# Hybrid encoder layer on eight cores: rotary tables of groups 1 to 3 sent behind the second x group, scores begun without the last rotary pair, value units sooner

## The chip, the cores and the metric

The kernel runs on the 8 NeuronCores of one Trainium2 chip. Each core computes one of the 8 batch entries by itself; nothing is exchanged between cores. A core has TensorE (PE, matrix products), VectorE (DVE), ScalarE (ACT), GpSimd (POOL) and SyncE (SP), each with its own instruction queue, and 16 transfer (DMA) engines that all queues share. SyncE, ScalarE and GpSimd issue transfers. The metric is the device time of one execution in microseconds (us), set by the slowest core.

## The reference

One encoder layer with `D_MODEL = 1024` and 2048 tokens per core: a mixer with two attention kinds on one input projection, then cross-attention into 256 memory tokens, then a squared-ReLU MLP, each with a layer norm. The change touches only the opening of the mixer:

```python
def rope(x, positions):          # d = 64, angles of 32 frequencies per token
    x1, x2 = xf[..., : d // 2], xf[..., d // 2:]
    return jnp.concatenate([x1 * cos - x2 * sin, x2 * cos + x1 * sin], axis=-1)

h = x @ w_in
qa, ka, va, qb, kb, vb = jnp.split(h, np.cumsum(IN_SPLITS)[:-1], axis=-1)
qa = rope(qa.reshape(B, S, N_HEADS_DIFF, 2, HEAD_DIM), positions)
ka = rope(ka.reshape(B, S, N_HEADS_DIFF, 2, HEAD_DIM), positions)
ya = diff_attention(qa, ka, va, lam_vecs, lambda_init, subln_g)      # chunk-causal softmax(a) - lam * softmax(b), 4 heads
yb = chunk_rel_attention(qb, kb, vb, rel_bias)                       # own chunk and 8 before, bias, 8 heads
x = layer_norm(alpha * x + concatenate(ya, yb) @ w_o)
```

## The kernel before

The program is written engine by engine: one list `ORDER` of units fixes the work, and each engine walks through it and takes its share of every unit. Engines meet by semaphores only, so the order inside an engine never changes. The 2048 tokens are 4 groups G of 512 (16 tiles t of 128).

**Inputs.** x arrives transposed as four groups x0 to x3, weights as pieces of 1 MB (bf16) that cycle through three ring slots. GpSimd issues them in this order: w0 and x0 in four parts each, alternating, then w1 and x1 in four parts each (line 671), then w2 (line 665), x2 and x3 whole (line 673). Each is cast from f32 while it is moved. Later pieces are issued by `piece(k)` (line 649) once the last user of the ring slot has run: piece 3 (weights of the chunk-attention values, slot 0) behind value unit 15, piece 4 (slot 1) behind projection (3,3), piece 5 (slot 2) behind projection (7,3).

**Projections.** A unit ("va", t) is the value projection of tile t, ("qk", c, G) one 128-column block c of the rotated queries (c 0 to 3) or keys (c 4 to 7) for group G; each is 8 matmuls of 512 columns into one PSUM bank. The first 12 units are run as three quads of four units with four waits, one for each part of the input (line 773). Units take the 8 banks in turn, so each waits until the one 8 units before it has been emptied. ScalarE empties value units (line 1016). `heads(half, G, extra)` writes the four blocks of a half with their rotaries, and puts one unit of `extra` behind each block.

**Rotary.** The sine and cosine of all angles are computed once into `ang_s` and `ang_c`, 32 rows for each group. They are spread to four row blocks each by small transfers: 16 of the cosine by SyncE (line 594) and 16 of the sine by ScalarE (line 1024), 4 for each group. A rotary ("rot", c, G) works on blocks c and c+1: VectorE makes four products out of PSUM with the tables of G (lines 1245 to 1250), GpSimd makes a difference and a sum (lines 680, 684) into two of the 8 buffers `turned`, and SyncE and ScalarE carry the rows to their place in `QKT`, two transfers of 32 KB each for either of the two (lines 601 and 1008). ScalarE does it in `second_head(n - 1)` at the next rotary, and for the last one at ("vb", 0). There are 16 rotaries, `ROPE`; the last is (6,3), key heads 2 and 3 of the last group. A buffer is reused four rotaries later, when all four of its transfers have landed.

**Attention.** Behind the projections come three units "vb" (values of the chunk part) and then units ("A", m), scores, and ("V", m), values. The first scores wait until all rotary rows have landed (line 812). One differential head with its two query blocks has 9 units, so the third head begins at unit 18. One "fill" unit follows each pair. The exponential of unit m goes to a buffer; the first ones lie where the rotary's product buffers are. The bias table of the chunk part is prepared on VectorE at unit 96 (lines 1269 and 1271); the chunk part begins at unit 144.

Of the kernel before, what the change touches and what calls it, by code (L numbers as in the profile page):

```python
# [13 lines left out]
AF = mybir.ActivationFunctionType  # L14
# [5 lines left out]
NG = 4  # L20
# [35 lines left out]
ATT = DIFF_UNITS + CHUNK_UNITS  # L56
N_DIFF = len(DIFF_UNITS)

ROPE = [(4 * half + c, G) for p in range(2) for half in range(2) for G in (2 * p, 2 * p + 1) for c in (0, 2)]
# [22 lines left out]
def place(m):  # L82
    return m % 4 if m < N_DIFF else m % 8
# [18 lines left out]
def projection_order():  # L102
    o = [("ang",), ("sin",), ("lam", 0)]
    o += [("ld", s, j) for j in range(4) for s in ("w0", "x0")]
    o += [("ld", s, j) for s in ("w1", "x1") for j in range(4)] + [("ld", "w2", 0), ("xld", 2), ("xld", 3)]
    o += [("va", t) for t in range(4)] + [("qk", c, 0) for c in range(4)] + [("rot", c, 0) for c in (0, 2)]
    o += [("lam", 1)] + [("va", t) for t in range(4, 8)]

    def heads(half, G, extra=()):
        extra = list(extra)  # L110
        out = []
        for c in range(4 * half, 4 * half + 4):
            out.append(("qk", c, G))
            if c % 2:
                out.append(("rot", c - 1, G))
            if extra:
                out.append(extra.pop(0))
        return out

    o += heads(0, 1) + heads(1, 0) + heads(1, 1)  # L120
    o += heads(0, 2, [("va", t) for t in range(8, 12)]) + heads(0, 3, [("va", t) for t in range(12, 16)])
    o += heads(1, 2) + heads(1, 3)
    return o + [("vb", 0), ("vb", 1), ("vb", 2)]


# [15 lines left out]
def attention_order():  # L141
    fills = fill_order()
    o = [("A", 0), ("A", 1)]
    later = {}

    def values(m):
        o.append(("V", m))
        if m == 96:
            o.append(("bt",))
        if closes(m):  # L150
            kind, g, h, _ = ATT[m]
            if kind == "d" and h == 3 and DIFF_SEQ.index(g) % 2 == 1:
                long = DIFF_SEQ[DIFF_SEQ.index(g) - 1]
                apart = (1, 2, 2, 3, 4, 6, 7) if g != DIFF_SEQ[-1] else (1, 3, 4, 6, 9, 11, 12)
                for n, unit in zip(apart, (("sq", long), ("sq", g), ("rs", long, g), ("nm", long), ("nm", g), ("dt", long),
                                           ("dt", g))):
                    later.setdefault(m + n, []).append(unit)
            if kind == "c":
                later.setdefault(m + 2, []).append(("ct", g, h))
        o.extend(later.pop(m, []))  # L160

    for m in range(0, N_DIFF, 2):
        first = closes(m)
        if first:
            values(m)
        o.extend([("A", m + 2), ("A", m + 3)])
        if not first:
            values(m)
        fill = fills.pop(0) if fills else []
        if opens(m + 1):  # L170
            o.extend(fill)
            fill = []
        values(m + 1)
        o.extend(fill)
    o.append(("A", N_DIFF + 2))
    for m in range(N_DIFF, len(ATT) + 1):
        if m + 3 < len(ATT):
            o.append(("A", m + 3))
        if m > N_DIFF:
            values(m - 1)  # L180
    return o, [u for m in sorted(later) for u in later[m]]
# [141 lines left out]
def build_program():  # L323
# [23 lines left out]
    with ExitStack() as st:  # L347
# [28 lines left out]
        smallf = f32(16)  # L376
# [205 lines left out]
        def _(e):  # L582
# [6 lines left out]
            e.wait_ge(s_sin, 1)  # L589
            for g in range(NG):  # L590
                rows, cs = slice(32 * g, 32 * g + 32), slice(g * 512, (g + 1) * 512)
                for r in range(4):
                    out = slice(32 * r, 32 * r + 32)
                    e.dma_start(out=cos_t[out, cs], in_=ang_c[rows, :]).then_inc(s_cos_t[g], 16)
            for n, (c, G) in enumerate(ROPE):
                for s in range(2):
                    u = 2 * n + s
                    e.wait_ge(s_rope, u + 1)
                    for i in range(2):
                        r = 64 * i + 32 * s  # L600
                        e.dma_start(out=QKT[r:r + 32, c, G * 512:(G + 1) * 512],
                                    in_=turned[u % 8][32 * i:32 * i + 32, :]).then_inc(s_turned[u % 8], 16)
            e.dma_start(out=BT, in_=bt_d.rearrange("h p j -> p h j")).then_inc(s_btin, 16)
            e.dma_start(out=btc_all, in_=btc_d).then_inc(s_btcin, 16)
# [132 lines left out]
        def _(e):  # L737
# [40 lines left out]
            for it in ORDER:  # L778
# [28 lines left out]
                elif k == "A":  # L807
                    m = it[1]
                    kind, g, h, i = ATT[m]
                    if m == 0:  # L810
                        for i in range(8):
                            e.wait_ge(s_turned[i], 256)
                        e.wait_ge(s_ones, 2)
                    if m == N_DIFF:
                        emptied(e, *[u for u in ORDER if u[0] == "qk" and u[1] >= 8])
                    b = claim(it)
# [171 lines left out]
        def _(e):  # L988
# [12 lines left out]
            def second_head(n):  # L1001
                c, G = ROPE[n]
                for s in range(2):
                    u = 2 * n + s
                    e.wait_ge(s_rope, u + 1)
                    for i in range(2):
                        r = 64 * i + 32 * s
                        e.dma_start(out=QKT[r:r + 32, c + 1, G * 512:(G + 1) * 512],  # L1008
                                    in_=turned[u % 8][64 + 32 * i:96 + 32 * i, :]).then_inc(s_turned[u % 8], 16)

            e.wait_ge(s_cf, 16)
            for it in ORDER:
# [4 lines left out]
                elif k == "sin":  # L1017
# [1 line left out]
                    e.activation(ang_c, ang_c, AF.Sin).then_inc(s_sin, 1)  # L1019
                    e.activation(ang_s, ang_s, AF.Sin).then_inc(s_sin, 1)  # L1020
                    e.wait_ge(s_sin, 2)
                    for g in range(NG):
                        for r in range(4):
                            e.dma_start(out=sin_t[32 * r:32 * r + 32, g * 512:(g + 1) * 512],
                                        in_=ang_s[32 * g:32 * g + 32, :]).then_inc(s_sin_t[g], 16)
                    e.wait_ge(s_le, 2)
                    e.activation(smallf[:, 1:2], smallf[:, 1:2], AF.Exp).then_inc(s_lx, 1)
                    e.activation(smallf[:, 2:3], smallf[:, 2:3], AF.Exp).then_inc(s_lx, 1)
                elif k == "rot":
                    n = ROPE.index(it[1:])  # L1030
                    if n >= 1:
                        second_head(n - 1)
                elif it == ("vb", 0):
                    second_head(len(ROPE) - 1)
                elif emptied_by.get(it) == "act":
                    b = ready(e, it)
                    if k == "vb":
# [14 lines left out]
                elif k == "A":  # L1052
                    m = it[1]
                    b = ready(e, it)
                    p = ptp[place(m)]
                    if m < N_DIFF:
                        w = 384 if ATT[m][1] == ATT[m][3] else 512
                        empties(e.activation(p[:, :, 0:w], pspair(b)[:, :, 0:w], AF.Exp, scale=0.125), it)  # L1058
                    else:
                        w = sum(j1 - j0 for _, _, j0, j1 in segments(m))  # L1060
                        if biases(m):
                            e.wait_ge(s_bias, up_to(m, biases))
                        empties(e.activation(p[:, :, 0:w], pspair(b)[:, :, 0:w], AF.Exp, scale=0.125), it)  # L1063
# [453 lines left out]
```

## Time and profile before

| | us |
|---|---|
| median of 3 timed runs | 1253.31 |
| lowest and highest of them | 1108.99 and 1276.71 |
| profiled execution | 1108.91 |
| its span on core 0, the slowest | 1107.4 |
| spans of the eight cores | 1102.1 to 1107.4 |
| TensorE busy, core 0 | 1011.7 (91%) |
| VectorE, ScalarE, GpSimd busy | 555.4, 462.5, 269.7 |

The profiled execution is one of the shorter ones, close to the lowest time. Its slowest core is the one that the profile's page describes. A "PE" row is a group of matmuls, with the time from the first start to the last end. "idle before" is the time in which the engine stood ahead of the row, and behind the arrow stands what ended it. ACTq and SPq are the queues of ScalarE and SyncE: the issuing of transfers. "To landing" is the time from the issue of a transfer until its semaphore shows that the data are there.

### The profile page before, as it was taken

To read this page: it belongs to the slowest core of one execution; us is meant where nothing else is said; L and a number is where in the kernel's file an instruction comes from. 1 tells how busy PE (TensorE), PEld (TensorE's weight loads), DVE (VectorE), ACT (ScalarE), POOL (GpSimd) and SP (SyncE) were. 2 spreads that over 40 slices of the span, in tenths; PEclk is the share of its full clock that TensorE was granted. 3 is DMA by queue.
4 is the path that set the end of the run, shared out by engine and by line. 5 is a ranking of instruction groups with operands and counts; after the bars stand their busy time and mean duration, and the time that the engine had idled before them with its cause. 6 is when DMAs were issued, how large, how long until landed. Compare 5 with 4: busy or idle time off the path is not lost.

```text
span 1107.4 us, 18910 instructions; the slowest of 8 cores (1102.1 to 1107.4 us)
## 1 busy us (share of the span) xinstructions
PE 1011.7 (91%) x6576; PEld 514.6 (46%) x6672; DVE 555.4 (50%) x896; ACT 462.5 (42%) x580; POOL 269.7 (24%) x264
## 2 busy tenths in 40 slices
PE   4998799999978677899998999999999999999995
PEld 1343355555765344444444444444444444444442
DVE  3355145444566766657474464333333333335788
ACT  0200355665667688365386748201210121013344
POOL 3355002012130200046258757600000000000002
PEclk9999899999999588999999999999999999999998
DMA  9946402020755620300004112213140314020122
GB/s 144 214 108 127 90 1 40 1 40 1 128 103 104 179 102 2 115 1 1 1 1 81 35 22 56 39 38 52 25 76 1 53 25 76 1 38 1 76 115 114
DMA packets 22250, 67.21 MB, mean 61 GB/s; under 512 B 4496, under 2 KB 9744, under 8 KB 18064
## 3 DMA queue, kind: packets, MB, share of 16 engines
q0 software_dynamic: 7056, 38.28, 20.2%
q1 hardware_dynamic: 11264, 24.58, 6.5%
q10 hardware_dynamic: 3840, 3.15, 1.0%
q8 instruction: 57, 0.93, 0.4%
q14 instruction: 33, 0.27, 0.1%
HBM read 89.58 MB, written 8.39 MB: 88 GB/s over the span
## 4 chain that ended last, share of the span: by engine, by line
PE 77%; DVE 7%; issue 5%; ACT 4%; DMA 3%; POOL 1%; ACTq 1%; DVEq 0%; POOLq 0%
PE psall L748 60%; PE psall L852 5%; PE psall L961 3%; DMA arena<-xt 3%; PE psall L823 3%; PE psall L831 2%; PE psall L864 2%; ACTq L1008 1%; DVE psall L1301 1%; PE psall L929 1%; DMA arena<-arena 1%; ACT arena L1058 1%; DVE arena L1208 1%; PE psall L754 1%; DVE arena L1326 1%
## 5 line engine op out<-in xcount | busy, mean ns | idle before, releaser
L748 PE MATMUL psall<-arena 128*128 128x512 bf16 (+1 forms) x3398 | 740.8, 374 | 17.7 <-DVE arena L1285 3.9
L748 PEld LDWEIGHTS psall<-arena 128*128 128x128 bf16 x3488 | 338.0, 98 | 396.2 <-issue 22.5
L1121 ACT ACTIVATE arena<-psall 128x1024 f32<-128x1024 f32 x64 | 65.2, 1023 | 306.1 <-PE psall L748 305.6
L1058 ACT ACTIVATE arena<-psall 128x1024 bf16<-128x1024 f32 (+1 forms) x144 | 132.7, 977 | 60.1 <-PE psall L823 59.9
L1380 DVE TENSOR_TENSOR arena<-arena,psall 128x1024 bf16<-128x1024 f32 x64 | 77.9, 1220 | 133.2 <-ACT arena L1121 133.2
L655 POOL TENSOR_TENSOR arena<-arena 128x1024 f32<-128x1024 f32 x32 | 75.4, 2356 | 91.5 <-ACT arena L1093 91.5
L649 POOL DMA_DIRECT2D arena<-wp x29 | 16.2, 559 | 310.5 <-PE psall L748 300.1
L852 PE MATMUL psall<-arena 128*128 128x129 bf16 x1088 | 77.7, 222 | 2.0 <-DVE arena L1208 1.6
L1063 ACT ACTIVATE arena<-psall 128x1024 bf16<-128x1024 f32 (+1 forms) x72 | 69.6, 1001 | 21.4 <-DVE psall L1301 21.1
L657 POOL TENSOR_TENSOR arena<-arena 128x1024 f32<-128x1024 f32 x32 | 75.3, 2354 | 4.6
L852 PEld LDWEIGHTS psall<-arena 128*128 128x128 bf16 x1088 | 65.0, 99 | 19.5 <-issue 14.8
L1407 DVE TENSOR_TENSOR arena<-arena,psall 128x1024 f32<-128x1024 f32 x32 | 39.1, 1221 | 69.2 <-PE psall L748 69.2
L961 PE MATMUL psall<-arena 128*128 128x512 bf16 x251 | 55.8, 379 | 5.4 <-DVE arena L1373 2.9
L1301 DVE TENSOR_TENSOR psall<-psall,arena 128x512 f32<-128x512 f32 (+1 forms) x76 | 44.5, 597 | 24.2 <-PE psall L831 23.9
L823 PE MATMUL psall<-arena 64*128 64x256 bf16 (+1 forms) x576 | 44.5, 269 | 11.7 <-DMA arena<-arena 6.6
L864 PE MATMUL psall<-arena 128*128 128x65 bf16 x560 | 35.0, 214 | 19.0 <-DVE arena L1326 15.5
L698 POOL MEMSET arena<- 64x128 f32 x32 | 6.8, 213 | 174.4 <-ACT arena L1058 174.3
L1348 DVE SCALAR_TENSOR_TENSOR arena<-arena,psall 128x1024 f32<-128x1024 f32 x32 | 39.0, 1220 | 11.3 <-PE psall L748 6.7
L864 PEld LDWEIGHTS psall<-arena 128*128 128x128 bf16 x560 | 25.9, 110 | 40.3 <-issue 40.3
L1373 DVE TENSOR_TENSOR arena<-arena,psall 128x1024 bf16<-128x1024 bf16 x16 | 19.5, 1218 | 47.8 <-ACT psall L1115 47.8
L773 PE MATMUL psall<-arena 128*128 128x512 bf16 x95 | 26.5, 435 | 18.3 <-DMA arena<-xt 15.3
L961 PEld LDWEIGHTS psall<-arena 128*128 128x128 bf16 x256 | 24.6, 98 | 35.0 <-issue 6.5
(115 smaller groups left out, 789.9 us busy)
## 6 DMA issues: line engine op xcount, KB each, us to landing
arena<-wp POOLq DMA_DIRECT2D x30, 1024.0 KB, 10.3
arena<-x SPq DMA_DIRECT2D x4, 2048.0 KB, 12.4
out<-arena SPq DMA_DIRECT2D x15, 512.0 KB, 2.6
arena<-lnp SPq DMA_DIRECT2D x3, 1024.0 KB, 7.3
arena<-wp POOLq DMA_DIRECT2D x8, 256.0 KB, 19.5
arena<-xt POOLq DMA_DIRECT2D x8, 256.0 KB, 24.5
arena<-xt POOLq DMA_DIRECT2D x2, 1024.0 KB, 47.3
arena<-arena SPq DMA_DIRECT2D x64, 32.0 KB, 7.0
```

Of the source, the lines that this page charges most:

```text
L655: step(e.tensor_tensor(X[t], X[t], GB[ln][:, 0, :], ALU.mult))
L657: e.tensor_tensor(X[t], X[t], GB[ln][:, 1, :], ALU.add).then_inc(s_aff[ln], 1)
L748: i = e.matmul(out, lhs, rhs, start=n == 0, stop=n == len(pairs) - 1)
L823: j = e.matmul(PS[b + t][:, 256 * q:256 * q + 256 - a], QKT[rows, 4 + h, kt * 128:(kt + 1) * 128], QKT[rows, h, g * 256 + a:g * 256 + 256] ...
L852: j = e.matmul(PS[b + t][:, q * 129:(q + 1) * 129], p[:, t, c:c + 128], VA[:, 2 * i + q2, h, 0:129], start=opens(m) and q2 == 0 and q == 0 ...
L864: j = e.matmul(PS[b + t][:, (c0 + n) * 65:(c0 + n + 1) * 65], p[:, t, at_ + n * 128:at_ + (n + 1) * 128], VB[:, kt, 2 * hp + t, 0:65], sta ...
L961: j = e.matmul(PS[b + half], PX[:, c, ts], VP[:, c, half * 512:(half + 1) * 512], start=c == 0, stop=c == 7)
L1058: empties(e.activation(p[:, :, 0:w], pspair(b)[:, :, 0:w], AF.Exp, scale=0.125), it)
L1063: empties(e.activation(p[:, :, 0:w], pspair(b)[:, :, 0:w], AF.Exp, scale=0.125), it)
L1121: e.activation(rl[n % 2].rearrange("p (t n) -> p t n", t=2), pspair(b), AF.Relu).then_inc(s_relu, 1)
L1301: e.tensor_tensor(pp, pp, BT[:, 2 * hp:2 * hp + 2, j0:j0 + wa], ALU.add).then_inc(s_bias, 1)
L1380: empties(e.tensor_tensor(HID[G][:, 2 * jj:2 * jj + 2, :], r2, pspair(b), ALU.mult), it)
```

## The change

Four edits. The tables of groups 1 to 3 are sent only once the last part of x1 has landed: on SyncE the 12 cosine transfers keep their place but wait for it, on ScalarE the 12 sine transfers move from the opening to behind the row transfers of rotary 0. Value units 8 to 11 are put between the blocks of `heads(1, 1)`, 12 to 15 between those of `heads(0, 2)`. The first scores wait for all rotaries but the last; the third head waits for that one, all of whose 8 row transfers are issued by SyncE; the exponential of unit 0 waits for its sums. The bias table is prepared at unit 30.

```diff
-    o += heads(0, 1) + heads(1, 0) + heads(1, 1)
-    o += heads(0, 2, [("va", t) for t in range(8, 12)]) + heads(0, 3, [("va", t) for t in range(12, 16)])
-    o += heads(1, 2) + heads(1, 3)
+    o += heads(0, 1) + heads(1, 0) + heads(1, 1, [("va", t) for t in range(8, 12)])
+    o += heads(0, 2, [("va", t) for t in range(12, 16)]) + heads(0, 3) + heads(1, 2) + heads(1, 3)
...
-        if m == 96:
+        if m == 30:
             o.append(("bt",))
...
                 rows, cs = slice(32 * g, 32 * g + 32), slice(g * 512, (g + 1) * 512)
+                if g == 1:
+                    e.wait_ge(s_part["x1"][3], 16)
                 for r in range(4):
...
-                    for i in range(2):
-                        r = 64 * i + 32 * s
-                        e.dma_start(out=QKT[r:r + 32, c, G * 512:(G + 1) * 512],
+                    for i in range(4 if n == len(ROPE) - 1 else 2):
+                        r = 64 * (i % 2) + 32 * s
+                        e.dma_start(out=QKT[r:r + 32, c + i // 2, G * 512:(G + 1) * 512],
...
                         for i in range(8):
-                            e.wait_ge(s_turned[i], 256)
+                            e.wait_ge(s_turned[i], 256 if i < 6 else 192)
                         e.wait_ge(s_ones, 2)
+                    if kind == "d" and h == 2 and ATT[m - 1][2] == 1 and m < 36:
+                        e.wait_ge(s_turned[6], 256)
+                        e.wait_ge(s_turned[7], 256)
...
-                    for g in range(NG):
+                    for r in range(4):
+                        e.dma_start(out=sin_t[32 * r:32 * r + 32, 0:512], in_=ang_s[0:32, :]).then_inc(s_sin_t[0], 16)
+                    e.wait_ge(s_le, 2)
+                    e.activation(smallf[:, 1:2], smallf[:, 1:2], AF.Exp).then_inc(s_lx, 1)
+                    e.activation(smallf[:, 2:3], smallf[:, 2:3], AF.Exp).then_inc(s_lx, 1)
+                elif it == ("rot", 2, 0):
+                    second_head(0)
+                    e.wait_ge(s_part["x1"][3], 16)
+                    for g in range(1, NG):
                         for r in range(4):
                             e.dma_start(out=sin_t[32 * r:32 * r + 32, g * 512:(g + 1) * 512],
                                         in_=ang_s[32 * g:32 * g + 32, :]).then_inc(s_sin_t[g], 16)
...
-                elif it == ("vb", 0):
-                    second_head(len(ROPE) - 1)
...
+                    if m == 0:
+                        e.wait_ge(s_rope, 32)
```

ScalarE at the start of the program, before (1024: table transfers; 1016: copies of value units; 1008: row transfers of rotaries):

```order
L1019 ACTIVATE arena<-arena 128x512
L1020 ACTIVATE arena<-arena 128x512
L1024 DMA arena<-arena 32x512 x16
L1027 ACTIVATE arena<-arena 128x1
L1028 ACTIVATE arena<-arena 128x1
L1016 CAST arena<-psall 128x4x128 x4
L1008 DMA arena<-arena 32x512 x4
L1016 CAST arena<-psall 128x4x128 x4
L1008 DMA arena<-arena 32x512 x24
```

The same place now (1027 and 1036: table transfers; 1020: copies; 1012: row transfers):

```order
L1023 ACTIVATE arena<-arena 128x512
L1024 ACTIVATE arena<-arena 128x512
L1027 DMA arena<-arena 32x512 x4
L1029 ACTIVATE arena<-arena 128x1
L1030 ACTIVATE arena<-arena 128x1
L1020 CAST arena<-psall 128x4x128 x4
L1012 DMA arena<-arena 32x512 x4
L1036 DMA arena<-arena 32x512 x12
L1020 CAST arena<-psall 128x4x128 x4
L1012 DMA arena<-arena 32x512 x16
```

Twelve table transfers moved from ahead of the first copies to between the row transfers of rotary 0 and the copies of value units 4 to 7.

GpSimd around the issues of weight pieces (649), among the rotary sums (680, 684), before; the full bank in brackets belongs to the unit that frees the ring slot:

```order
L680 TENSOR_TENSOR arena<-arena 128x512 [waits rope_products,rope_rows4]
L684 TENSOR_TENSOR arena<-arena 128x512 [waits free_b0,free_b2,rope_rows5]
L649 DMA arena<-wp 128x4096 [waits full_b6]
L680 TENSOR_TENSOR arena<-arena 128x512 [waits rope_products,rope_rows6]
L684 TENSOR_TENSOR arena<-arena 128x512 [waits free_b4,free_b6,rope_rows7]
L649 DMA arena<-wp 128x4096 [waits full_b7]
```

The same place now (650; 681, 685):

```order
L681 TENSOR_TENSOR arena<-arena 128x512 [waits rope_products,rope_rows2]
L685 TENSOR_TENSOR arena<-arena 128x512 [waits free_b0,free_b2,rope_rows3]
L650 DMA arena<-wp 128x4096 [waits full_b3]
L681 TENSOR_TENSOR arena<-arena 128x512 [waits rope_products,rope_rows4]
L685 TENSOR_TENSOR arena<-arena 128x512 [waits free_b4,free_b5,rope_rows5]
L650 DMA arena<-wp 128x4096 [waits full_b7]
```

In before the first of the two issues is piece 4 (unit (3,3), bank 6) and the second piece 3 (value unit 15, bank 7). Now piece 3 is the first, one rotary sooner and ahead of piece 4 (unit (3,3), bank 7).

VectorE around the 30th unit, before (1279: copies of fill units; 1208 to 1217: a head's end):

```order
L1217 SCALAR_TENSOR_TENSOR arena<-arena 128x128 x2
L1279 CAST arena<-psall 128x512 x3
L1208 COPY arena<-psall 128x516
L1210 RECIPROCAL arena<-arena 128x4
L1212 TENSOR_SCALAR arena<-arena 128x2
```

The same place now (1278 and 1280: the bias table):

```order
L1226 SCALAR_TENSOR_TENSOR arena<-arena 128x128 x2
L1288 CAST arena<-psall 128x512
L1278 TENSOR_SCALAR arena<-arena 128x256 x8
L1280 TENSOR_SCALAR arena<-arena 128x2048
L1288 CAST arena<-psall 128x512 x2
L1217 COPY arena<-psall 128x516
```

The nine instructions of the bias table stand behind the first of three copies.

## Rows read from the trace of the kernel before

**Rows 1.** which core was slowest: span and mean granted clock
```profile
core 0: 1107.4 us, clock 0.968
```

**Rows 2.** timeline of TensorE: start, duration, engine, line, operation, [idle before <- releaser]
```profile
24.86 1.89 PE L773 MATMUL psall<-arena 128*128 128x512 bf16 x8 [1.09 <-DMA arena<-xt]
...
37.70 7.07 PE L773 MATMUL psall<-arena 128*128 128x512 bf16 x32 [0.50 <-DMA arena<-xt]
44.60 62.32 PE L748 MATMUL psall<-arena 128*128 128x512 bf16 x282
110.20 5.34 PE L748 MATMUL psall<-arena 128*128 128x512 bf16 x23 [3.28 <-DMA arena<-wp]
122.09 0.93 PE L823 MATMUL psall<-arena 64*128 64x256 bf16 x8 [6.55 <-DMA arena<-arena]
```

**Rows 3.** waits of TensorE, 0 to 200 us: total, times, longest
```profile
PE psall L773 <- DMA arena<-xt: 15.3, 4, 11.4
PE psall L823 <- DMA arena<-arena: 6.6, 1, 6.6
PE psall L748 <- DMA arena<-wp: 3.3, 1, 3.3
```

**Rows 4.** ScalarE table transfers: ns to issue, first and last start, us to landing
```profile
L1024 ACTq DMA_DIRECT2D arena<-arena x16: 607/617/1676, 17.1 to 29.2; - x16
...
DMA to landing us min/median/max: 7.3/8.4/13.0
```

**Rows 5.** last parts of x1 (line 671), then x2, x3 (line 673), as rows 4
```profile
L671 POOL DMA_DIRECT2D arena<-xt x2: 646/650/654, 9.0 to 9.5; - x2
...
DMA to landing us min/median/max: 30.7/31.6/32.5
...
L673 POOL DMA_DIRECT2D arena<-xt x2: 668/755/842, 10.6 to 11.1; - x2
...
DMA to landing us min/median/max: 44.5/47.3/50.1
```

**Rows 6.** VectorE: a rotary product, a copy behind its idle time, lines 1269 and 1271
```profile
48.53 0.69 DVE L1245 TENSOR_TENSOR arena<-psall,arena 128x512 f32<-128x512 f32 x1 [6.36 <-PE psall L748]
...
178.90 0.69 DVE L1279 CAST arena<-psall 128x512 bf16<-128x512 f32 x1 [5.29 <-PE psall L748]
...
L1269 DVE TENSOR_SCALAR arena<-arena x8: 348/348/349, 289.3 to 291.1; 128x256 f32<-128x256 f32 x8
...
L1271 DVE TENSOR_SCALAR arena<-arena x1: 1227/1227/1227, 291.6 to 291.6; 128x2048 f32<-128x2048 f32 x1
```

**Rows 7.** ScalarE's row transfers, line 1008, in three stretches, as rows 4
```profile
L1008 ACTq DMA_DIRECT2D arena<-arena x8: 514/613/865, 39.4 to 47.1; - x8
...
DMA to landing us min/median/max: 8.2/12.4/14.7
...
L1008 ACTq DMA_DIRECT2D arena<-arena x2: 555/584/612, 91.1 to 91.6; - x2
...
DMA to landing us min/median/max: 1.8/1.8/1.9
...
L1008 ACTq DMA_DIRECT2D arena<-arena x6: 557/589/1646, 108.8 to 113.1; - x6
...
DMA to landing us min/median/max: 8.2/9.0/10.8
```

**Rows 8.** stretches, core 0 then core 3: busy times, then PEclk, DMA share, GB/s
```profile
116.00:120.00 4.00, 0.00 (x0) 0.00 (x0) 0.00 (x0) 0.22 (x1) 0.00 (x0) 0.84 0.96 225
...
128.00:130.00 2.00, 2.00 (x14) 0.73 (x12) 0.25 (x1) 0.00 (x0) 0.00 (x0) 0.77 0.00 0
...
110.00:114.00 4.00, 3.23 (x9) 1.21 (x10) 0.17 (x1) 0.00 (x0) 1.26 (x1) 0.57 1.12 158
```

**Rows 9.** GpSimd's issues of weight pieces among the rotary sums
```profile
95.64 0.57 POOL L649 DMA_DIRECT2D arena<-wp  x1
...
107.71 0.57 POOL L649 DMA_DIRECT2D arena<-wp  x1
```

More of the change, by code:

```diff
@@ L1025, in _ @@
                                         in_=ang_s[32 * g:32 * g + 32, :]).then_inc(s_sin_t[g], 16)
-                    e.wait_ge(s_le, 2)
-                    e.activation(smallf[:, 1:2], smallf[:, 1:2], AF.Exp).then_inc(s_lx, 1)
-                    e.activation(smallf[:, 2:3], smallf[:, 2:3], AF.Exp).then_inc(s_lx, 1)
                 elif k == "rot":
```

## Prediction

> **What bounds the kernel now.** I read the spans of the eight cores first [rows 1]: core 0 is the slowest with 1107.4 us, and the profiled execution took 1108.9 us, so 1.5 us lie around the span. All sums below are made against 1108.9. The three timed runs had a median of 1253.31 and a lowest time of 1108.99; the profiled execution is of the kind of the lowest, so my forecast is for such executions. Next the order of TensorE's work over the first 130 us [rows 2] and its waits [rows 3]. TensorE is busy for 91% of the span, so almost anything that takes one of its waits away in this opening moves the whole rest forward. The opening has these waits: 15.3 us for x parts (11.4 of them before any data are there), 3.3 us for the weights of the first value units (up to 110.20), and 6.6 us for the last rotary rows (up to 122.09). Between 44.60 and 106.92 TensorE does not wait at all: 36 projection units of 8 matmuls in 62.3 us, 1.73 us a unit.
>
> **1. The tables (sent late).** Five input parts after the last x part of group 0 (four of w1, then the first of x1) start their matmuls between 24.86 and 37.70, that is 2.57 us apart [rows 2]. In that stretch the 32 table transfers run beside them; ScalarE's sixteen are issued from 17.1 to 29.8 [rows 4]. Without tables the same queue moves four parts' worth (a whole x group) in 61.2 − 55.1 = 6.1 us, 1.53 us a part [rows 5]. TensorE itself needs 1.73 us a part, so without any table it would save 5 x (2.57 − 1.75) = 4.1 us. A quarter of the tables stays ahead. Bounds: 3.1 (three quarters) and 4.1; I take 3.5. The second x group's quad then ends at 41.3 instead of 44.8, and its last part lands at about 38.5 instead of 42.0 (9.5 + 32.5) [rows 5].
>
> What this moves: ScalarE now has, behind the four row transfers of rotary 0, a wait for x1's last part and 12 table issues. Its 16 issues took 12.7 us, 0.79 us each [rows 4]; these take 9.5 us, from 38.6 to 48.1. Behind them stand the four copies of value units 4 to 7, which free the banks of unit (4,0); TensorE wants the first at 41.3 + 4 x 1.73 = 48.2. That is about 0.5 us of wait. On SyncE the 12 cosine issues stand ahead of all rotary rows; VectorE's third rotary (0,1), which ran at 48.53 [rows 6], needs both tables of group 1.
>
> When do these land? By then w2, x2 and x3 fill the transfer engines. In the kernel before, ScalarE's row transfers of 39.4 to 47.1 were in just this state: the first landed at 47.6, the eighth at 47.1 + 14.7 = 61.8 [rows 7]. In the changed kernel the sines of group 1 are the fifth to eighth of that stream, and the stream starts 3.5 us sooner. So they land at about 58.3; the other bound is 53, if late issue rather than the queue made the eighth late. The rotary then starts at 58.3, not at 48.53 − 3.5 = 45.0. Its third product frees the bank that unit (4,1) claims, 1.9 us later: 60.2. TensorE wants it at 44.8 + 8 x 1.73 − 3.5 + 0.5 = 55.6. **So a new wait of some 4.6 us takes the place of the 3.5 us gained**: +1.6 us net at unit (4,1), −3.0 at the early bound (no wait beyond ScalarE's). A wait of this length can also drop the clock: on core 3, in the stretch 110 to 114 behind its own weight wait, TensorE ran with a mean granted clock of 0.57 [rows 8], which is 4 x 0.43 = 1.7 us of work lost. Half of that, 0.9, gives **+2.5 us** for this part. After it nothing is late: rotaries follow each other 2.8 us apart, TensorE asks for one every 3.5 us, and while value units stand between them every 6.9 us; x2 (before: 55.1) is wanted at 62.
>
> **2. Value units 8 to 15 sooner.** The 36 units stay the same in number and length; what moves is the moment at which unit 15 gives ring slot 0 free. The weights of the first value units of the chunk part are issued at 95.64 today, behind another piece, and land at 110.0; TensorE waits 3.3 us [rows 3, 9]. In the new order unit 15 is four units sooner and stands ahead of the other piece: issued near 89.5 in before's time, landed by 100 to 104, wanted at 109. The whole wait goes: **−3.3 us**. No cover is lost by it.
>
> **3. Scores without the last rotary pair.** Today TensorE finishes its value units at 115.5 and stands until 122.09 for the last row transfer of ScalarE, issued at 113.1 and over 8 us under way [rows 2, 3, 7]. Now it waits for pair 14 only. With part 1, projections end at 109.4 and value units at 114.7. Pair 14's sums are done at about 110.3 (before 107.8), its last issues at 111. In a quiet queue a row transfer lands in 1.8 us [rows 7], which gives 113: hidden. In before's queue it would take 10 us. Which? The next weight piece is issued at 107.71 [rows 9], at the same place behind pair 14 in both kernels, and its data start over 2 us later, so the last rows come just ahead of it. In before the queue was still full of the two earlier pieces; with slot 0's piece some 5 us sooner these are through, so I take the quiet case. The 6.6 us go, of which 0.3 stay: **−6.3 us**. The other bound is a landing at 121, which leaves 1 us of gain. The exponential of unit 0 now waits for the last sum, 113.7 at the latest: before it needs it. The wait for rows 6 and 7 ahead of the third head comes some 30 us later and costs nothing.
>
> With the stand shortened, the clock stays up. Today it drops in the stretch 116 to 120 and comes back in 128 to 130 [rows 8]: 6.8 us of work at the lower of the two levels (1.2 instead of 2.4 GHz), which is 3.4 us if TensorE alone set the pace; the exponentials set part of it. I take **−2 us** (bounds 0 and −3.4).
>
> **4. The bias table.** Eight subtractions of 0.35 us and one product of 1.23 us, 4.0 us of VectorE [rows 6], move from unit 96 to unit 30. There VectorE stood idle for 5.3 us ahead of 178.90 [rows 6]: 0. Were that cover gone, two copies would be 4 us late and TensorE, one bank ahead, would wait under 1 us. At its old place TensorE had no wait, so its going brings 0. Its input is issued behind the rows, 40 us ahead of use.
>
> **Sum.** 1108.9 + 2.5 − 3.3 − 6.3 − 2.0 = 1099.8. About 1100 us.
>
> **A rule beside it.** The Trainium skill, DMA: Bandwidth & Descriptors, section Queues, rings and completion order, says that each transfer engine takes turns between its queues, a packet at a time. It speaks against the late tables: the queues that carry them get one turn for each large weight packet. The trace agrees [rows 5, 7]: a row transfer of 32 KB took 14.7 us while x3 was loading and 1.8 us in quiet.
>
> **The rivals.** (a) The group 1 sines land by 55: for it speaks that the first of the stream took only 8.2 us [rows 7], against it the growth to 14.7. Then part 1 is worth −3.0: 1094. 20%. (b) The last rows of pair 14 are caught behind the weight piece as before: for it, 8.2 to 10.8 us for the six transfers issued from 108.8 on [rows 7]; against it, the emptier queue. Then the first scores come at 117 to 121 instead of 122.1, whatever the value units gained, and the clock still drops: 1104 to 1108. 15%. (c) **Slower:** the late tables stall more than all the rest brings. ScalarE's 12 issues would have to block until earlier transfers land, 2 us each (eight landed from 47.6 to 61.8 [rows 7]): 38.6 + 24 = 62.6, the copies of value units 4 to 7 behind them, unit (4,0) at 63.1 and (4,1) at 70.0, 11.4 us later than the 58.6 of before, with a clock drop of up to 3.4 us on top: 1108.9 + 14.8 − 11.6 = 1112. It decides where (4,1) is more than 11.6 us late, clock counted in. Against it: the 16 issues took 0.79 us each although each transfer was 7.3 to 13 us under way [rows 4], so at least ten stood open at once. 6%. (d) The reordering does not do what it says: the weight wait is that of the queue, not of the issue. Then 3.3 stays: 1103.
>
> **How the numbers follow.** The forecast (its own range 1096 to 1104) has 57%, rivals (a) 20%, (b) 15%, (c) 6%, (d) 2%. The range from 1091 to 1109 takes in (a) and (b). 2% is 22 us, about what a measurement of this kernel can tell from no change: 1087 and 1131. Faster by more needs (a) and also more than the two later waits of [rows 3] whole: 3%. Slower by more needs (c) twice over: 2%. Within: 95%.
>
> **What would show it.** VectorE's third rotary near 58 and not 45, with a TensorE wait of 4 to 5 us for it; the x1 quad ending near 41; ScalarE's 12 issues from 38 to 48; no weight wait at the value units; the first scores at 114 to 116; no clock stretch at half there. A first score after 120, or a wait of over 8 us ahead of unit (4,1), would make the prediction wrong.

## The result, and the profile after

| | before | changed |
|---|---|---|
| median of undisturbed runs | 1109.4 | 1113.5 |
| profiled execution's slowest span | 1107.4 (core 0) | 1111.9 (core 3) |
| first scores, mean of eight cores (lowest to highest) | 120.3 (117.9 to 122.2) | 124.0 (120.8 to 126.9) |

The ratio of changed to before is 1.0037, 95% interval [1.0026, 1.0048]: slower by some 4 us, within 2%, where 1100 us was forecast (0.991). Executions in which a whole die runs at a lower clock are left out of every ratio, as they occur with either kernel.

The slowest core is now core 3. Its TensorE waits over 0 to 200 us (total, times, longest):

```profile
PE psall L774 <- DMA arena<-xt: 15.9, 3, 11.2
PE psall L827 <- DMA arena<-arena: 8.6, 1, 8.6
PE psall L749 <- DVE arena L1258: 5.8, 1, 5.8
```

Against [rows 3], which are of core 0: the weight wait at the value units is gone, the wait for rotary rows is 8.6 us instead of 6.6 (on core 3 it was 4.5, shown below), and a wait of 5.8 us for VectorE is new. The timeline of the same engine, columns as in [rows 2]:

```profile
28.35 13.97 PE L774 MATMUL psall<-arena 128*128 128x512 bf16 x64 [0.90 <-DMA arena<-wp]
42.16 13.98 PE L749 MATMUL psall<-arena 128*128 128x512 bf16 x64
61.89 56.45 PE L749 MATMUL psall<-arena 128*128 128x512 bf16 x248 [5.76 <-DVE arena L1258]
126.94 0.93 PE L827 MATMUL psall<-arena 64*128 64x256 bf16 x8 [8.59 <-DMA arena<-arena]
```

The x1 quad ends at 42.2 instead of 44.7, so the early gain is there. After 8 units TensorE stands idle until 61.89 (such a time is called a stand below). The 31 units behind it take 56.45 us where 31 x 1.73 = 53.6 are needed. Then it stands again, until 126.94. Before, on this same core, the first scores began at 122.15:

```profile
44.57 62.32 PE L748 MATMUL psall<-arena 128*128 128x512 bf16 x288
110.77 6.85 PE L748 MATMUL psall<-arena 128*128 128x512 bf16 x24 [3.88 <-DMA arena<-wp]
122.15 0.93 PE L823 MATMUL psall<-arena 64*128 64x256 bf16 x8 [4.54 <-DMA arena<-arena]
```

**The first stand.** ScalarE's queue, then the first product of VectorE's third rotary:

```profile
37.59 2.50 ACTq L1012 DMA_DIRECT2D arena<-arena  x4
40.17 7.97 ACTq L1036 DMA_DIRECT2D arena<-arena  x12
48.24 0.59 ACT L1020 CAST arena<-psall 128x512 bf16<-128x512 f32 x1 [19.95 <-issue]
```

```profile
59.86 0.69 DVE L1254 TENSOR_TENSOR arena<-psall,arena 128x512 f32<-128x512 f32 x1 [19.45 <-DMA arena<-arena]
```

The twelve sine transfers (line 1036) are issued from 40.2 to 48.1 and land 13.1 to 18.6 us later:

```profile
L1036 ACTq DMA_DIRECT2D arena<-arena x12: 539/607/913, 40.2 to 47.5; - x12
...
  DVE arena L1254: 19.5, 1
...
DMA to landing us min/median/max: 13.1/16.2/18.6
```

VectorE stands idle for 19.5 us until those of group 1 are there. These are the first four of the twelve; the fourth, issued at 42.1, lands 17.6 us later at 59.7. TensorE's granted clock falls to the lower of its two levels behind its stand (stretch, its length, PE busy, PEclk, DMA share, GB/s of core 3):

```profile
56.00:62.00 6.00, 0.24 (x2) 0.89 0.92 230
62.00:66.00 4.00, 4.00 (x10) 0.50 0.52 144
66.00:70.00 4.00, 4.00 (x16) 0.81 0.32 86
122.00:127.00 5.00, 0.06 (x2) 0.51 0.99 233
127.00:132.00 5.00, 4.02 (x32) 0.50 0.45 138
132.00:136.00 4.00, 4.00 (x36) 0.95 0.00 0
```

**The second stand.** GpSimd's order before the first scores (L650: a weight piece is issued; L681, L685: rotary sums):

```profile
94.96 0.58 POOL L650 DMA_DIRECT2D arena<-wp  x1
...
100.17 0.57 POOL L650 DMA_DIRECT2D arena<-wp  x1
...
111.61 1.27 POOL L681 TENSOR_TENSOR arena<-arena 128x512 bf16<-128x512 f32 x1 [1.04 <-DMA arena<-arena]
114.01 1.27 POOL L685 TENSOR_TENSOR arena<-arena 128x512 bf16<-128x512 f32 x1 [1.13 <-DMA arena<-arena]
115.23 0.58 POOL L650 DMA_DIRECT2D arena<-wp  x1
115.82 1.28 POOL L681 TENSOR_TENSOR arena<-arena 128x512 bf16<-128x512 f32 x1
```

Pieces 3 and 4 go out at 94.96 and 100.17 and fill the transfer engines. Rotary sums now wait for a buffer whose rows are still under way (1.04 and 1.13 us), and piece 5 goes out at 115.23, right between pair 14's sums and the landing of its rows. ScalarE's row transfers of that time (line 1012, first those issued from 99.1 to 111.2, then from 112.3 on; ns to issue, first and last start, us to landing):

```profile
L1012 ACTq DMA_DIRECT2D arena<-arena x15: 517/654/1132, 99.1 to 111.2; - x15
...
DMA to landing us min/median/max: 5.5/9.8/12.7
...
L1012 ACTq DMA_DIRECT2D arena<-arena x5: 517/597/759, 112.3 to 115.9; - x5
...
DMA to landing us min/median/max: 4.2/5.3/10.3
```

Piece 5, issued at 115.23, lands 10.7 us later at 125.9. The last row transfer, issued at 115.9, lands 10.3 us later at 126.2; the first scores follow at 126.94.

### The profile page after: what moved, and what is told of

The parts are those of the page before. It is cut to its first block, busy times and chain, and to the rows that moved or that the text cites. A ratio compares the mean times of both kernels' runs of the same rounds, so it can differ in the third digit from the quotient of the medians.

```text
span 1111.9 us, 19009 instructions; the slowest of 8 cores (1106.3 to 1111.9 us)
## 1 busy us (share of the span) xinstructions
PE 1020.5 (92%) x6672; PEld 516.4 (46%) x6672; DVE 556.0 (50%) x896; ACT 463.4 (42%) x580; POOL 269.0 (24%) x264
## 4 chain that ended last, share of the span: by engine, by line
PE 75%; DVE 8%; issue 5%; DMA 5%; ACT 4%; POOL 1%; ACTq 1%; DVEq 0%; SPq 0%; POOLq 0%
PE psall L749 59%; PE psall L856 5%; DMA arena<-arena 3%; PE psall L965 3%; PE psall L827 3%; DMA arena<-wp 2%; PE psall L835 2%; PE psall L868 2%; DVE psall L1310 1%; PE psall L933 1%; DVE arena L1335 1%; ACT arena L1067 1%; ACT arena L1072 1%; DVE arena L1217 1%; ACT arena L1097 1%
## 5 line engine op out<-in xcount | busy, mean ns | idle before, releaser
L749 PE MATMUL psall<-arena 128*128 128x512 bf16 (+1 forms) x3488 | 753.7, 376 | 14.1 <-DVE arena L1258 5.8
L749 PEld LDWEIGHTS psall<-arena 128*128 128x128 bf16 x3488 | 338.8, 98 | 400.5 <-issue 27.8
L650 POOL DMA_DIRECT2D arena<-wp x29 | 15.9, 550 | 307.9 <-PE psall L749 297.6
L856 PEld LDWEIGHTS psall<-arena 128*128 128x128 bf16 x1088 | 65.3, 99 | 19.4 <-issue 14.6
L965 PE MATMUL psall<-arena 128*128 128x512 bf16 x256 | 56.9, 379 | 4.8 <-DVE arena L1382 2.9
L868 PEld LDWEIGHTS psall<-arena 128*128 128x128 bf16 x560 | 26.4, 111 | 39.1 <-issue 39.1
L1382 DVE TENSOR_TENSOR arena<-arena,psall 128x1024 bf16<-128x1024 bf16 x16 | 19.5, 1218 | 47.7 <-ACT psall L1124 47.7
L835 PE MATMUL psall<-arena 64*128 64x384 bf16 (+3 forms) x224 | 34.0, 363 | 8.5 <-ACT arena L1072 8.0
L1254 DVE TENSOR_TENSOR arena<-psall,arena 128x512 f32<-128x512 f32 x16 | 11.1, 691 | 60.3 <-PE psall L749 19.9
```

Source lines behind the costliest of these rows:

```text
L749: i = e.matmul(out, lhs, rhs, start=n == 0, stop=n == len(pairs) - 1)
L835: j = e.matmul(PS[b + t][:, at_:at_ + j1 - j0], QKT[rows, 12 + hp, kt * 128:(kt + 1) * 128], QKT[rows, 8 + hp, 128 * kt + j0:128 * kt + j1 ...
L856: j = e.matmul(PS[b + t][:, q * 129:(q + 1) * 129], p[:, t, c:c + 128], VA[:, 2 * i + q2, h, 0:129], start=opens(m) and q2 == 0 and q == 0 ...
L868: j = e.matmul(PS[b + t][:, (c0 + n) * 65:(c0 + n + 1) * 65], p[:, t, at_ + n * 128:at_ + (n + 1) * 128], VB[:, kt, 2 * hp + t, 0:65], sta ...
L965: j = e.matmul(PS[b + half], PX[:, c, ts], VP[:, c, half * 512:(half + 1) * 512], start=c == 0, stop=c == 7)
```

## The experiments

Two theories stood at the start. **A:** the loss comes from the late tables, and the other edits bring about what was forecast. **B:** the other edits are worth nothing as they stand, because large weight pieces hold the last rows back whenever those are issued. The kernels were run on three chips, and each ratio is to the kernel before on the same chip. From the second set on, each expectation names its own.

**All but the tables.** The changed kernel with both table hunks undone.

```diff
-                if g == 1:
-                    e.wait_ge(s_part["x1"][3], 16)
...
-                elif it == ("rot", 2, 0):
...
-                    for g in range(1, NG):
```

> The whole change without the late tables. Theory A (tables are the one loss, the rest works as forecast): no wait at (4,1), no weight wait ahead of the value units, first scores at 113 to 115: ratio 0.990 to 0.993. Theory B, the rest does not work by itself, since the rows of pair 14 are caught behind the weight pieces in any case: the weight wait goes, but the stand ahead of the first scores grows by as much, first scores at 120 to 123: ratio 0.998 to 1.002.

Measured: 1109.1 us, ratio 1.0000 [0.9990, 1.0009]. The timeline of TensorE on its slowest core, 3:

```profile
45.51 67.50 PE L747 MATMUL psall<-arena 128*128 128x512 bf16 x312
119.76 0.93 PE L825 MATMUL psall<-arena 64*128 64x256 bf16 x8 [6.75 <-DMA arena<-arena]
```

The weights are in time: 39 units run without a break. Most of the time won is spent in a longer wait for rows: 6.8 us here, where core 3 of the kernel before had 4.5. First scores come at 118.0 on the mean of the cores instead of 120.3, and mean spans are 1.3 us shorter, but the slowest core of an execution is not measurably so. The time of the execution is set by the slowest core, so that decides for B on these edits. Why the slowest core gains less than the mean is not settled.

**The tables alone, twice.** The kernel before with only those hunks.

```diff
+                if g == 1:
+                    e.wait_ge(s_part["x1"][3], 16)
...
+                elif it == ("rot", 2, 0):
+                    second_head(0)
+                    e.wait_ge(s_part["x1"][3], 16)
+                    for g in range(1, NG):
```

> The kernel before with the late tables alone; the order of units, the scores' wait and the bias table stay. Theory A, the late tables cost time: unit (4,1) starts at 61 to 62 instead of 58.4 behind a wait of about 5.8 us, the clock drops in the stretch behind it and takes another 2 to 3 us of work, and nothing later gives this back: ratio 1.003 to 1.006 (1112 to 1115 us). Rival, the late tables gain or are neutral and the loss of the whole change comes from its other edits: ratio 0.997 to 1.001.

> The kernel before with only the late tables, once more and on whichever chip it falls. Theory A (the long 0.81 stretch from 70 us on is a property of that chip, which had it in some runs of the kernel before too; the stand at unit (4,1) only makes it likelier): without it the slowest core takes what the undisturbed cores took, 1110 to 1112 us of span, 1111 to 1114 in all, ratio 1.002 to 1.004. Theory B (late tables alone bring it anywhere, by the order of the units): 1130 to 1134 again, ratio near 1.021.

Measured first: 1132.9 us, ratio 1.0217 [1.0203, 1.0230]; again, on another chip: 1115.7 us, ratio 1.0060 [1.0048, 1.0072]. In the profiled execution of the first, cores 0 to 5 took 1128 to 1133 us and cores 6 and 7 only 1112.0 and 1110.0. Cores 0 and 6 in stretches (busy times and counts of PE, PEld, DVE, ACT, POOL, then PEclk, DMA share, GB/s):

```profile
70.00:120.00 50.00, 50.00 (x192) 20.75 (x191) 23.32 (x38) 4.68 (x8) 24.74 (x22) 0.81 0.43 90
140.00:200.00 60.00, 59.26 (x476) 32.76 (x474) 18.97 (x52) 30.34 (x35) 1.79 (x7) 0.81 0.10 19
...
70.00:120.00 50.00, 46.32 (x209) 20.57 (x208) 26.70 (x44) 4.69 (x8) 28.99 (x25) 0.97 0.55 108
140.00:200.00 60.00, 56.67 (x540) 32.87 (x538) 27.47 (x72) 35.97 (x46) 9.51 (x17) 1.00 0.10 19
```

So some cores ran at 0.81 of the clock for about 160 us; this did not return on the other chip. The price of the tables is that of the repeat, 1115.7 against 1109.3 for the kernel before on that chip: 6.4 us, more than its theory A gave (a ratio of at most 1.004). TensorE's waits on its slowest core:

```profile
PE psall L825 <- DMA arena<-arena: 6.2, 1, 6.2
PE psall L750 <- DVE arena L1256: 5.5, 1, 5.5
PE psall L750 <- DMA arena<-wp: 3.1, 1, 3.1
```

The stand is purely added, and both later waits remain. The added 6.4 us and the neutral rest do not quite add up to the 4 us measured together; why is not settled.

**The value units alone.**

```diff
-    o += heads(0, 1) + heads(1, 0) + heads(1, 1)
+    o += heads(0, 1) + heads(1, 0) + heads(1, 1, [("va", t) for t in range(8, 12)])
```

> The kernel before with value units 8 to 15 sooner and nothing else. Theory B: the weight wait of 3.3 us goes, but the last rotaries now follow each other without value units between them while two weight pieces fill the transfer engines; the rows land later, and the first scores, which wait for all of them, come at 123 to 126: ratio 1.000 to 1.004. Rival, the 3.3 us are a gain of their own: ratio 0.996 to 0.998.

Measured: 1109.3 us, ratio 1.0001 [0.9992, 1.0011]. The weight wait is gone and the row wait is the longer by about as much. TensorE on the slowest core:

```profile
121.76 0.93 PE L822 MATMUL psall<-arena 64*128 64x256 bf16 x8 [10.37 <-DMA arena<-arena]
```

The ratio is theory B's. Its first scores were not: they come at 121.8 here at the latest, not at 123 to 126. Removing the first of two waits in a row brings nothing if what ends the second does not move.

**The changed kernel with pieces 4 and 5 put off.** In the planner of the pieces:

```diff
             issued[q] = soon[0] if soon else freed[q]
+            if q in (4, 5):
+                issued[q] = ("V", 0)
```

> The changed kernel with weight pieces 4 and 5 issued behind the first attention values instead of as soon as their ring slots are free (their first use is over 30 us later). Theory B, those two pieces hold up the rotary rows: the rows of pair 14 land within 3 us of their issue, TensorE goes from the value units straight to the scores at 118 to 119 instead of 126.9, and the clock stays up there: 9 to 10 us less than the changed kernel, ratio to before 0.994 to 0.996. Rival, the rows are late because there are too many of them in the queues of SyncE and ScalarE: first scores still after 124, ratio 1.002 or more.

Measured: 1105.78 us in one execution. In the seven others (1125 to 1129 us) two or four cores were some 20 to 25 us longer at a mean clock of 0.93 to 0.95, as with the tables alone on this chip, so no ratio is given. In the profiled one these are cores 6 and 7; core 3 is undisturbed and ends at 1099.8:

```profile
60.31 56.54 PE L751 MATMUL psall<-arena 128*128 128x512 bf16 x248 [4.78 <-DVE arena L1260]
116.79 0.34 PE L829 MATMUL psall<-arena 64*128 64x256 bf16 x4
```

The wait for rows is gone on all eight cores, and the scores follow the value units at once. The table stand is still there. The one undisturbed execution is 7.7 us under the changed kernel, where 9 to 10 were expected.

**Only piece 5 put off**, the piece that goes out behind pair 14 (the same edit with `q in (5,)`).

> The changed kernel with only piece 5 (the one issued right behind pair 14) put off to the first value unit of attention. Theory A (piece 5 catches the rows of pair 14): the row wait of 8.6 us falls to 2 to 4 us (the sums themselves were 1 us late for rows behind pieces 3 and 4), first scores 120 to 122 instead of 127, cores without the 0.81 stretch 1103 to 1107. Theory B (the delay is made before, by pieces 3 and 4 between 97 and 111, and the chain of the rotaries never recovers): wait 7 to 8 us, first scores 126, 1110 to 1113. Cores with the long 0.81 stretch, if any, end 20 to 25 us later.

Measured: 1108.3 us, ratio 0.9986 [0.9976, 0.9996], 5 us under the changed kernel. TensorE on its slowest core:

```profile
61.56 56.27 PE L751 MATMUL psall<-arena 128*128 128x512 bf16 x248 [5.71 <-DVE arena L1260]
120.67 0.63 PE L829 MATMUL psall<-arena 64*128 64x256 bf16 x8 [2.83 <-DMA arena<-arena]
```

Of the 8.6 us of waiting, piece 5 makes about 6. The remaining 2.8 went when piece 4 was put off as well, with piece 3 left where it was, so they need piece 4.

**The rest without the tables, pieces 4 and 5 put off.**

> The three other edits without the late tables, and weight pieces 4 and 5 issued only at the first value unit of attention. Theory A (the last row transfers are late because large weight pieces share the transfer engines with them; the tables have their own, separate effect): the last waited row lands with the sums of pair 14, near 110 to 112, the wait of 6.8 us ahead of the first scores falls to under 1 us, no half-clock stretch behind it, no long 0.81 stretch either because there is no early stand: 1109.2 - 6.8 + 0.5 - 1.5 = 1101, ratio 0.991 to 0.994. Theory B (the row transfers are late by the rotary chain or their own queues): wait stays 5 to 7 us, ratio 1.000. Theory C (any kernel that has no stand at the first scores falls into the long 0.81 stretch on some cores): 1120 to 1128, as with the late tables.

Measured: 1099.2 us, ratio 0.9905 [0.9889, 0.9921], by the mechanism of theory A here and a little better than its 0.991 to 0.994. Its last row transfers (line 1012) on its slowest core:

```profile
L1012 ACTq DMA_DIRECT2D arena<-arena x6: 516/593/865, 105.6 to 109.5; - x6
...
DMA to landing us min/median/max: 1.9/1.9/2.1
```

The first scores begin on that core at 112.77, straight behind the value units. The same transfers that took 8.2 to 10.8 us before [rows 7] land in 1.9: piece 3, issued at 89.5, had landed at 100.0, and pieces 4 and 5 were issued only from 114.86 on. This is the quiet queue that the forecast had assumed.

**The kernel before, pieces put off, without and with the edit on the last pair.** The two lines of the planner on the kernel before; then with the changed waits and the last pair's rows on SyncE.

> The kernel before, with pieces 4 and 5 issued at the first value unit of attention and nothing else changed. Theory A (both waits of the opening's end, 3.3 us for weights and 6.6 us for rows, are made by the large pieces that share the transfer engines): the weights are there when wanted, the last rows land about 2 us behind their issue, first scores near 114 to 115 instead of 122: 1109.5 - 7.5 - 1.5 = 1100 to 1102, ratio 0.991 to 0.993. Theory B (the edits on the last pair and on the value units are needed for it): first scores 118 or later, ratio 0.996 or more.

> As before, and the first scores do not wait for the last rotary pair; value units and tables as in the kernel before. Theory A: the pair's wait that is then left (some 2 us of rows, landing behind the last value unit) goes: first scores 112 to 113, 1098 to 1100, ratio 0.989 to 0.991, the same as with the value units moved (0.9905). Theory B (moving the value units is what brings the weights in time): a weight wait of 2 to 4 us stays, 1101 to 1103.

Measured: ratio 0.9934 [0.9921, 0.9947] and 0.9926 [0.9913, 0.9938]. The two lines alone bring 7 us of the 10. In the first the weight wait is gone too, and the scores still wait 2.4 us for the last pair. TensorE on its slowest core:

```profile
113.47 0.93 PE L825 MATMUL psall<-arena 64*128 64x256 bf16 x8 [2.35 <-DMA arena<-arena]
```

The second takes this wait away (first scores behind value units ending at 113.4) and leaves a weight wait of 0.3 us. So the waits went as theory A said, but the gain was smaller: 0.9926 lies outside its 0.989 to 0.991, and the intervals of the two kernels overlap. Against 0.9905 with the value units moved, some 2 us are left for that move, again with intervals that overlap.

**Group 1's tables early again**, alone and with the pieces put off.

```diff
-                if g == 1:
+                if g == 2:
                     e.wait_ge(s_part["x1"][3], 16)
...
-                    for r in range(4):
-                        e.dma_start(out=sin_t[32 * r:32 * r + 32, 0:512], in_=ang_s[0:32, :]).then_inc(s_sin_t[0], 16)
+                    for g in range(2):
...
-                    for g in range(1, NG):
+                    for g in range(2, NG):
```

> The changed kernel, but with the tables of group 1 sent early too; only those of groups 2 and 3 wait for x1. Theory A (the new wait at unit (4,1) is the landing of group 1's tables behind x2 and x3): the third rotary runs near 46 again, the wait of 5.8 us and its half-clock stretch (2.9 us) go, half of the early gain (about 1.7 us) stays; the wait for the last rows remains 7 to 9 us: 1113.8 - 5.8 - 2.9 + 1.7 = 1107, ratio 0.996 to 0.999. Theory B (group 2's tables, wanted some 14 us later, are as late as group 1's were): a new wait at the blocks of group 2 or at unit (4,2) instead, ratio 1.002 to 1.005.

> As before with group 1's tables early, and pieces 4 and 5 issued at the first value unit of attention. Theory A: both waits gone, first scores near 113 to 114: 1107 - 7 = 1099 to 1101, ratio 0.990 to 0.993, a little under the kernel without late tables. Theory B (the tables' stand remains in another place): first scores near 117, 1103 to 1105. Theory C (0.81 stretch without a stand): 1118 to 1125.

Measured: 1106.8 us, ratio 0.9972 [0.9961, 0.9982], and 1098.1 us, ratio 0.9895 [0.9874, 0.9916]. In the first, VectorE's third rotary starts at 46.73, when TensorE has filled its bank; the stand with its clock loss is gone, the wait for rows is not. TensorE of its slowest core:

```profile
42.80 67.66 PE L749 MATMUL psall<-arena 128*128 128x512 bf16 x312
119.41 0.93 PE L827 MATMUL psall<-arena 64*128 64x256 bf16 x8 [8.95 <-DMA arena<-arena]
```

So the stand belonged to group 1's tables alone; those of groups 2 and 3 may be late. It cost 1113.5 − 1106.8 = 6.7 us. With all tables early the ratio was 1.0000, with only groups 2 and 3 late it is 0.9972: the early gain that the forecast put at 3.5 us is there, some 3 us, once nothing waits for the late tables.

**The bias table back at unit 96**, on the kernel just shown with the pieces put off.

```diff
-        if m == 30:
+        if m == 96:
```

> The changed kernel with group 1's tables early and late pieces, but the bias table prepared at unit 96 as before. Both theories of the main question: the same as with unit 30, 1098.4 +- 0.7, ratio 0.989 to 0.990. If the move had a cost or gain of its own, it would be up to 4 us either way.

Measured: 1098.02 us, ratio 0.9893 [0.9880, 0.9906]. Its place makes no difference. The last two kernels beat the kernel before by 1% and the changed one by a little more.

## Why the prediction was wrong

Its sum was 1108.9 + 2.5 − 3.3 − 6.3 − 2.0 = 1099.8. By its steps, on core 3:

- **The early gain** held: the quad ended at 42.2, forecast 41.3, with x1's last part landing at 39.9 where 38.5 was forecast.
- **The table stand** was foreseen in place and cause, with ScalarE's issues from 38.6 to 48.1 (measured 40.2 to 48.1) and VectorE's third rotary at 58.3 (59.86). Its size was short: unit (4,1) at 61.89 instead of 60.2, **+1.7 us**, and behind it the clock took 2.9 us where half a drop of 0.9 was counted, **+2.0 us**. The lower bound (landing by 53) and rival (a) are out.
- **The value units** did what was said: no weight wait is left. That this is worth 3.3 us was wrong by itself, since the row wait grows by the same amount; in the sum it only counted together with the next step.
- **The step that failed is the third**, "I take the quiet case" for the last rows. It reasoned that pieces 3 and 4 would be through, and that piece 5's data start behind the rows. But the pieces went out at 94.96 and 100.17, the second landing 12.9 us later at 113.1, so pair 14's sums were late by what their buffers still had under way, and piece 5, issued at 115.23, caught rows issued until 115.9. The wait was 8.6 us, not 0.3: **+8.3 us**. With piece 5 alone put off it was 2.8, and with piece 4 too it was gone. That the last row would be issued 0.7 us behind piece 5 (111 against 110.3) was forecast rightly; that it would get through ahead of it was the error. This was rival (b), held at 15%, and with it came the clock drop, forecast to go: **+2.0 us**. From the first scores to the end both kernels take the same, 1108.9 − 122.1 = 986.8 before and 1113.8 − 126.9 = 986.9 now, so nothing of the drop was won back.
- **The bias table** at nothing was right.

The error could have been read from the trace of the kernel before. The forecast put the 8.2 to 10.8 us of its last rows [rows 7] down to the two earlier pieces. The later of these, on core 0:

```profile
L649 POOL DMA_DIRECT2D arena<-wp x1: 573/573/573, 95.6 to 95.6; - x1
...
DMA to landing us min/median/max: 14.3/14.3/14.3
```

It had landed at 109.9, and still the two rows issued at 112.5 and 113.1 took 8.2 and 8.6 us. The only large piece then under way was piece 5, issued at 107.71 and landing 11.8 us later at 119.5. Sending piece 3 sooner could not change that.

The corrections add up to 1.7 + 2.0 + 8.3 + 2.0 = 14.0, and 1099.8 + 14.0 = 1113.8, the time of the profiled execution. That it fits so closely is partly luck, as the forecast was read from core 0 and the corrections from core 3. Rival (b) had the first scores at 117 to 121 and 1104 to 1108 us; with the 3.7 us by which the first stand was short it reaches 1108 to 1112, still short of 1113.8. The text had priced the two one at a time. Rival (c), the slower one, needed unit (4,1) to be 11.6 us later than before, clock counted in; it was 3.3 later (61.89 against 58.6) and the clock took 2.9 more, so the loss came from the combination.

A source of error lay in the choice of rows as well. The forecast read core 0, one of four cores with a long weight wait and first scores at 122. Core 1 of the same execution shows less:

```profile
42.93 62.32 PE L748 MATMUL psall<-arena 128*128 128x512 bf16 x288
107.25 5.34 PE L748 MATMUL psall<-arena 128*128 128x512 bf16 x24 [2.00 <-DMA arena<-wp]
118.03 0.93 PE L823 MATMUL psall<-arena 64*128 64x256 bf16 x8 [5.44 <-DMA arena<-arena]
```

The row wait is 4.5 to 6.6 us on all eight, the weight wait at most 2.0 us on four of them and 3.3 to 3.9 on the others: a sign that only the row wait was of like size on all.

## What to carry to other kernels

Small transfers on which the next stage waits, and large prefetches that nobody wants soon, should not be issued in the same stretch: here two lines that put two weight pieces off, from 91.9 and 107.7 to 115.5 and 116.1 us, brought 7 us, where the three edits other than the tables brought nothing by themselves. Where two waits stand in a row, price them as one, by what ends the second. When a transfer is moved later to relieve the start, ask what fills the queue at its new place, and move only the part that isn't wanted next.

## What was not expected of the hardware

**Small transfers beside large ones.** Row transfers of 32 KB took 1.9 us with no weight piece under way and a median of 9.8 us (5.5 to 12.7) beside pieces 3 and 4. Over 97 to 111 the transfer engines of core 3 were busy for 0.98 of the time at 170 GB/s in the changed kernel (last three columns: PEclk, DMA share, GB/s):

```profile
97.00:111.00 14.00, 14.00 (x66) 6.37 (x65) 10.12 (x17) 0.00 (x0) 10.52 (x9) 1.00 0.98 170
```

On the slowest core of the kernel without the tables and with the pieces put off it was 0.47 of the time at 123 GB/s:

```profile
97.00:111.00 14.00, 13.89 (x65) 6.31 (x66) 10.29 (x18) 0.00 (x0) 10.18 (x9) 1.00 0.47 123
```

The Trainium skill, DMA: Bandwidth & Descriptors, section Queues, rings and completion order, says that a transfer's semaphore write lands only after every earlier write of that transfer engine, across its queues. That fits the trace of the changed kernel, where piece 5 shows as landed at 125.9 and the last row, issued 0.7 us behind it, at 126.2; no run here separates it from the taking of turns.

**A long stretch at 0.81.** On one chip, TensorE of some cores ran with a granted clock of 0.81 from about 70 to about 232 us, neither of its two levels, which made these cores some 20 to 25 us longer. The traces show it for one execution each of two kernels, the tables alone and the pieces put off; for the other executions only spans and mean clocks (0.93 to 0.95 of such cores) say so. It came on neighbouring pairs of cores (0 and 1, 2 and 3, 4 and 5, 6 and 7), in 11 of the 13 executions of these two kernels, which both have the stand at unit (4,1); a few executions of the kernel before were longer on such pairs there too. On two other chips two kernels with the same stand (17 executions) did not show it. But one execution of the kernel with group 1's tables early, which has no stand, had cores 2 and 3 at 1125.7 and 1127.5 us with mean clocks of 0.94 on another chip. So neither the chip nor the stand is shown to be the cause. The Trainium skill, TensorE: Matmul & The Clock Gate, section Seeing it yourself, describes a peak-current limiter of 13/16 (1.95 GHz) that takes a whole die once three of its cores run dense matmuls. The level agrees with 0.81. The extent does not: here it was pairs of cores, and cores 6 and 7 ran beside them at 0.97 to 1.00.
